# A transformer kernel on one core: in the feed-forward networks, the 512-column products of a gate and an up slab ahead of their 256-column ones, and four small moves beside it

**Profile.** The page is one execution under the profiler, slowest core; times in us unless marked ns, Lnnn a source line. Parts: engine busy times, 40 slices in busy tenths (PEclk is TensorE's granted clock), DMA queues, the critical chain, the costliest instruction groups (busy, mean ns, idle before and its releaser), DMA issues.

```text
span 961.2 us, 13438 instructions
## 1 busy us (share of the span) xinstructions
PE 953.2 (99%) x5418; PEld 827.7 (86%) x5418; DVE 740.0 (77%) x1145; ACT 544.8 (57%) x838; POOL 34.2 (4%) x58
## 2 busy tenths in 40 slices
PE   9999999999999999999999999999999999999997
PEld 7999989888888888888888888888888888888886
DVE  7799978788877767988678878766897678766563
ACT  6745553565455656665565454656776675454551
POOL 2000000020000001000000000001000100000000
PEclk9999999999999999999999999999999999999999
DMA  9877788498777753776467677763743266668511
GB/s 366 335 276 263 262 308 313 173 200 343 269 295 300 286 204 135 270 269 264 185 248 296 247 293 271 270 250 137 241 138 125 88 243 239 219 184 320 176 44 45
DMA packets 33151, 225.64 MB, mean 235 GB/s; under 512 B 4058, under 2 KB 4341, under 8 KB 6720
## 3 DMA queue, kind: packets, MB, share of 16 engines
q1 hardware_dynamic: 30960, 219.43, 61.8%
q0 software_dynamic: 1696, 5.08, 2.0%
q10 hardware_dynamic: 432, 0.26, 0.1%
HBM read 223.49 MB, written 1.26 MB: 234 GB/s over the span
## 4 chain that ended last, share of the span: by engine, by line
PE 93%; DVE 2%; DMA 2%; ACT 2%; SPq 0%; POOL 0%; issue 0%; DVEq 0%
PE psum L623 30%; PE psum L628 16%; PE psum L668 10%; PE psum L669 10%; PE psum L670 10%; PE psum L585 3%; PE psum L586 3%; PE psum L587 3%; DMA raw<-in_qk 2%; PE psum L888 2%; PE psum L740 1%; PE psum L739 1%; PE psum L741 1%; PE psum L320 1%; PE psum L956 1%; PE psum L601 0%
## 5 line engine op out<-in xcount | busy, mean ns | idle before, releaser
L512 DVE TENSOR_TENSOR low<-raw,high 128x2048 fp32r<-128x2048 f32 (+1 forms) x160 | 361.1, 2275 | 95.1 <-ACT high L506 95.0
L506 ACT ACTIVATE high<-raw 128x2048 fp32r<-128x2048 f32 (+1 forms) x160 | 299.9, 1897 | 15.1 <-DMA raw<-in_moba_qk 4.8
L623 PE MATMUL psum<-h_both,high 128*128 128x512 f32 x1272 | 305.3, 392 | 0.0
L623 PEld LDWEIGHTS psum<-h_both,high 128*128 128x128 f32 x1272 | 235.5, 188 | 48.2 <-issue 1.5
L628 PEld LDWEIGHTS psum<-h_both,low 128*128 128x128 f32 x1312 | 168.3, 191 | 6.4
L628 PE MATMUL psum<-h_both,low 128*128 128x256 f32 x1312 | 170.2, 283 | 0.0
L668 PE MATMUL psum<-high,y_hi 128*128 128x512 f32 x328 | 129.3, 394 | 0.0
L669 PE MATMUL psum<-low,y_hi 128*128 128x512 f32 x328 | 128.1, 391 | 0.0
L670 PE MATMUL psum<-high,y_lo 128*128 128x512 f32 x328 | 127.8, 390 | 0.0
L635 ACT ACTIVATE work_v<-psum 128x256 f32<-128x256 f32 x120 | 45.6, 383 | 142.2 <-PE psum L628 142.2
L521 DVE CUSTOM_DVE_ANT_0 raw<-raw,c_row 128x1024 f32<-128x1024 f32 x96 | 113.4, 1219 | 0.0
(11 more groups left out here) (195 smaller groups left out, 1033.6 us busy)
## 6 DMA issues: line engine op xcount, KB each, us to landing
raw<-in_gate_up SPq DMA_DIRECT2D x66, 1024.0 KB, 5.5
raw<-in_ada SPq DMA_DIRECT2D x48, 1024.0 KB, 4.9
raw<-in_down SPq DMA_DIRECT2D x33, 1024.0 KB, 4.9
raw<-in_mix SPq DMA_DIRECT2D x14, 1024.0 KB, 6.9
raw<-in_moba_qk SPq DMA_DIRECT2D x8, 1024.0 KB, 5.2
raw<-in_diff_qk SPq DMA_DIRECT2D x8, 1024.0 KB, 4.9
raw<-in_qk SPq DMA_DIRECT2D x4, 1024.0 KB, 16.2
raw<-in_branch SPq DMA_DIRECT2D x4, 1024.0 KB, 6.3
```

The lines of the kernel that those rows point to most:

```text
L506: nc.scalar.activation(high[n % N_HI][:, s], raw[i % N_RAW][:, s], ACT.Copy).then_inc(*rounded.up(n if key is None else key))
L512: nc.vector.tensor_tensor(low[i % N_RAW][:, s], raw[i % N_RAW][:, s], high[n % N_HI][:, s].bitcast(F32), ALU.subtract).then_inc(*rest.up(key))
L623: nc.tensor.matmul(o[:, :], a, h_both[:, k, :, :], start=k == 0, stop=False)
```

**Starting point.**

- median of 3 runs: 962.9 us
- the profiled execution, its own time: 962.54 us
- its span in the profile: 961.2 us
- PE busy: 953.2 us (99%)
- PEld (weight loads, beside PE): 827.7 us (86%)
- DVE (VectorE) busy: 740.0 us (77%)
- ACT (ScalarE) busy: 544.8 us (57%)
- POOL (GpSimd) busy: 34.2 us (4%)
- granted TensorE clock, share of full speed: 0.999
- DMA: 225.64 MB, 235 GB/s over the span

**Reference program.**

```python
def swiglu(h, w_gate_up, w_down):
    gu = jnp.einsum("bsd,df->bsf", h, w_gate_up)
    g, u = jnp.split(gu, 2, axis=-1)
    return jnp.einsum("bsf,fd->bsd", jax.nn.silu(g) * u, w_down)

x = x + rmsnorm(f, norm_ffn_post[l])          # f is the network's output
mod = (c_act @ ada_w[i] + ada_b[i])[:, None, :]   # shifts, scales and gates of a modulated layer
```

**Modification.** In groups 2 to 10 of each network the 32 wide products of the gate and the up slab come first, then the 32 narrow ones. `pe_both` is split in two for that, and group 1 and all other users of it keep the old order. Beside it: slab 1 of the stream (`v1`, 1) is rounded and subtracted in two halves, and PE waits for the first half and then, midway, for the second; the transposes of tile 0 at stage 1 stand three products later; and three `pool_gain` wait for the scaled halves of tile 1 (stages 1, 3 and 4) ahead of their first DMA.

```diff
         def pe_both(name, index, ready, alias=(), begun=False, at=(None, None)):
+            yield from pe_both_high(name, index, ready, begun, at)
+            yield from pe_both_low(name, index, alias)
+
+        def pe_both_high(name, index, ready, begun=False, at=(None, None)):
...
             yield from pe.wait_ge(rounded, n)
...
+        def pe_both_low(name, index, alias=()):
+            n = NUM[name, index]
+            wl = low[SLOT[n]][:, :].rearrange("p (k n) -> p k n", k=KC)
             yield from pe.wait_ge(rest, n)
...
-                    yield from pe.wait_ge(rest, n)
+                    yield from pe.wait_ge(rest, (1, "a") if n == 1 else n)
...
                 for k in range(kcs):
+                    if n == 1 and k == kcs // 2:
+                        yield from pe.wait_ge(rest, n)
...
             for g in range(1, FG):
-                yield from pe_both(gate_up, base * 2 * FG + g, h_ready(before), begun=g == 1)
+                gate, up = (gate_up, base * 2 * FG + g), (gate_up, base * 2 * FG + FG + g)
                 if g == 1:
+                    yield from pe_both(*gate, h_ready(before), begun=True)
                     yield from pe_turn_rows(f)
-                yield from pe_both(gate_up, base * 2 * FG + FG + g, h_ready(before), [("up", f)] if g == FG - 1 else [])
+                    yield from pe_both(*up, h_ready(before))
+                else:
+                    yield from pe_both_high(*gate, h_ready(before))
+                    yield from pe_both_high(*up, h_ready(before))
+                    yield from pe_both_low(*gate)
+                    yield from pe_both_low(*up, [("up", f)] if g == FG - 1 else [])
                 if g < FG - 2:
                     yield from pe_down(f, g - 1)
-            turn = {(1, 0, 1): lambda: pe_turn(behind, 0)} if behind != 5 else {}
+            hook = (1, 1, 1, 0) if behind == 1 else (1, 0, 1)
+            turn = {hook: lambda: pe_turn(behind, 0)} if behind != 5 else {}
...
+            for i, kind, m in act.items(1):
+                yield from act_round(1, 1, slice(0, SLAB // 2), (1, "a"))
+                yield from act_round(1, 1, slice(SLAB // 2, SLAB))
             yield from act_split(AHEAD)
...
+            for i, kind, m in dve.items(1):
+                yield from dve_rest(1, 1, slice(0, SLAB // 2), (1, "a"))
+                yield from dve_rest(1, 1, slice(SLAB // 2, SLAB))
             yield from dve_split(AHEAD)
...
             yield from pool_post_norm(1)
+            yield from pool.wait_ge(scaled, (1, NT - 1, 1))
             yield from pool_gain(0, 1, 0)
```

More of the change, by code:

```diff
@@ L608, in pe_both @@
             wh = high[n % N_HI][:, :].rearrange("p (k n) -> p k n", k=KC)
-            wl = low[SLOT[n]][:, :].rearrange("p (k n) -> p k n", k=KC)
             for j in range(2):
@@ L1701, in gpsimd @@
             yield from pool_post_norm(3)
+            yield from pool.wait_ge(scaled, (3, NT - 1, 1))
             yield from pool_gain(1, 0, 1)
@@ L1705, in gpsimd @@
             yield from pool_post_norm(4)
+            yield from pool.wait_ge(scaled, (4, NT - 1, 1))
             yield from pool_gain(1, 1, 2)
```

**After the run.** Slower: a run takes 0.52% more time than it did.

The changed kernel takes 967.79 us (median of 6 runs, 967.41 to 970.04), the kernel before 962.85 beside it (6 runs): ratio 1.0052, 95% interval 1.0041 to 1.0062. The profiled execution took 967.62 us, 5.08 more than the one of before.

A forecast was written before the change was run, and what follows sets the result against it. PE, busy 953.2 of 961.2 us, was taken as the bound. Terms 2.3 + 3.0 + 0.65 + 0.15 − 0.4 + 0 = 5.7 us on 962.54 gave 968.2, median 968.6; range 964.6 to 970.2.

The forecast's parts named there:

- The first wait: Group 10's up waits for the bank of group 9's up: join 0.61 late, 0.76 us per network, 2.3 in three.
- The two small terms: Added to a wait's lateness: 0.04 us for the signal and 0.11 for the later successor of a paused product.
- The second wait: Group 10's downs wait for `y_lo`, 1.34 late: 1.5 us each in networks 0 and 1, none in 2; 3.0 together.
- one of the two waits: Rival, 9 in 100: only one wait appears; 966.3 without the first, 965.6 with the first alone.
- The middle groups: Groups 2 to 8: a down slab behind each group leaves room, so PE waits nowhere and the added cost is 0.
- 4.9 us of room: Groups 2 to 8: up's first bank wanted at 13.0 us after the gate's narrow products start, join done at 8.08.
- PE's pace: Wide and narrow products keep 228 and 119 ns; nothing is lost at a passage between them, so regrouping gains 0.
- faster: Rival, 4 in 100: wide products run better in rows of 32, deciding from 35 ns per removed passage; 960.4.
- The transposes of stage 1: Moved back three products, 0.68 us; tile 1 becomes later, costing about 0.65 as the scaling has a trifle of room.
- 0.15 shows: VectorE's remainder makes the norm 0.15 us late: hidden at stage 1 by the moved transposes, paid at stage 3.
- GpSimd's waits: Keeping the DMA issue off the scaling gives 0.2 us at stage 1, 0.2 at stage 3, 0 at stage 4.
- The start: Slab 1 in halves starts 0.3 us earlier, but the `ck` wait grows from 0.4 to 0.7: net 0.

The follow-up runs named there:

- e1: The changed kernel without the small moves (halves of slab 1, later transposes, GpSimd's waits), so the regrouping of groups 2 to 10 alone: 967.83 us, ratio 1.005.
- e5: The kernel before with wide products first in groups 9 and 10 alone, small moves as before: 968.26 us, ratio 1.0056.
- e4: On top of e1, ScalarE and VectorE handle the next slab ahead of the gate's copies and joins in groups 2 to 10: 962.38 us, ratio 0.9995.
- e3: The kernel before with wide products first in groups 2 to 8 alone, groups 9 and 10 and small moves as before: 965.43 us, ratio 1.0025.
- e11: On top of e3, ScalarE and VectorE handle the next slab ahead of the gate's copies in group 8 alone: 962.64 us, ratio 0.9995.
- e12: The changed kernel with the transposes of tile 0 at stage 1 back at their old place: 967.58 us, ratio 1.0056.
- e7: The kernel before with slab 1 in halves alone: 962.88 us, ratio 1.0001.
- e6: The kernel before with GpSimd's three waits alone: 962.41 us, ratio 0.9995.
- e9: On top of e1, ScalarE and VectorE handle the next slab ahead of the gate's copies in group 9 alone: 967.75 us, ratio 1.005.
- e8: The kernel before, PE's order kept, with ScalarE and VectorE handling the next slab ahead of the gate's copies in groups 2 to 10: 962.72 us, ratio 0.9999.
- e2: The kernel before with the small moves alone (slab 1 in halves, later stage 1 transposes, GpSimd's three waits): 962.37 us, ratio 0.9996.

**Why the prediction was right, and where it was not.**

**The first wait.** Foreseen at the up of group 10 in each network, 0.76 each. Start to start it is 0.972 in place of 0.227, and the product after it follows in 0.31: 0.82 by the offsets, 2.46 in all against 2.3. The lateness is the foreseen 0.61: PE would have gone on at 345.32 + 3.65 = 348.97, and the join is done at 349.58. The two small terms were mis-sized: from there to PE's start it takes 0.14 where I had 0.04, and the successor comes 0.08 later where I had 0.11. That it comes from the rounding between SiLU and the up's copies is shown by e1, e5 and e4.

**The second wait.** Foreseen in networks 0 and 1 only, 1.5 each. It is 1.38 start to start and 0.08 at the next product, 1.51 by the offsets in network 1; network 2 has none. The place and the size are right, and the rival "one of the two waits" falls, but the size is partly luck. In network 0 PE is ready for the last down at 357.28 + 5.47 = 362.75, and `y_lo` is done at 363.98: 1.23 late where I had 1.34, as the up's joins of group 10 take 0.75 there and not the 0.86 of before. The 0.14 in place of 0.04 makes up for it.

**The middle groups.** "4.9 us of room" is true of the banks: no wait there in any trace. "The added cost is 0 there" holds in the changed kernel, but the reason was incomplete: I asked only whether PE waits inside group 2 to 8, and not what group 8 hands on to 9 and 10. e3 pays 2.5 us for that, and e11 shows the origin.

**PE's pace.** Foreseen 0, measured 0.020 us less in each group: 0.42 in the 21 groups 2 to 8 of the changed kernel. In e4, where no wait disturbs it, the offset falls by 0.18 over groups 2 to 10 of each network, 0.54 in 27 groups. 32 wide products take 334.23 to 341.49 in the changed kernel, 32 narrow ones 353.45 to 357.28, 7.26 + 3.83 = 11.09 against 2 x (3.65 + 1.91) = 11.12 from the earlier trace rows; by the offsets the gain is 20 ns a group, 10 ns for each passage that went, hardly more than the rounding of such rows. "Nothing is lost at a passage" was too strong for rows of two decimals; the rival "faster" wanted 35 ns.

**The transposes of stage 1.** Costed at 0.65, measured 0.68 at tile 1 (0.41 to 1.09) less 0.09 at tile 0. The reason that I gave for what they hide, a norm late by 0.15, hardly showed. The first tiny sum of the norm is late as worked out, 3.78 behind the down where the earlier trace rows have 3.64:

```profile
367.90 0.15 DVE L358 SCALAR_TENSOR_TENSOR stat<-stat 128x1 f32<-128x1 f32 x1
```

The step that failed is the next one, that "0.15 shows": PE's own products behind the pause are 0.08 late as well, and at the transposes of tile 0 there is left 0.04 in e1 (0.365 behind the product before, 0.320 before the change) and 0.01 at stage 3 of the changed kernel (0.327). Where the 0.35 stands at tile 0 of stage 1, the gap is 0.69 in e12 with the new order and 0.67 in e7 with the old one: 0.02 for the late norm.

**GpSimd's waits.** −0.2 and −0.2, as foreseen, in e6. The scaling at stage 1 runs for 0.88 in the changed kernel, with the transfer's issue behind it:

```profile
381.66 0.88 DVE L369 TENSOR_SCALAR work<-x_res,stat 128x512 f32<-128x512 f32 x2 [0.66 <-POOL stat L364]
...
382.97 0.97 POOL L486 DMA_DIRECT2D gain_dram<-gain_col  x1 [1.34 <-DVE work L369]
```

The Trainium skill ("SBUF — State Buffer", section "Who interferes with whom") has VectorE in its two-port mode and GpSimd exclude each other: whichever comes first blocks the other for its whole instruction. By that rule the wait would have given back 1.0 at each stage; 0.2 were measured, so for a DMA issue on GpSimd, taken as one instruction of 1.05 us, these traces do not bear it out. The scalings of the kernel before say more (22 instructions; shortest, median and longest in ns):

```profile
L369 DVE TENSOR_SCALAR work<-x_res,stat x22: 479/486/790, 6.6 to 777.6; 128x512 f32<-128x512 f32 x22
```

At 378.62 and at 667.59 the first of the two instructions takes 0.49 beside the issue, as anywhere else, and only the second takes 0.79. Whether that one ran slower throughout or stood still for 0.3 the rows do not tell.

**The start.** Foreseen "net 0" with a `ck` wait of 0.7. It is 1.38, and the changed kernel is 0.33 late behind it. These 0.33 are those of the landing of `in_qk`, which this execution has at 23.68 and the one of before at 23.35:

```profile
23.68 1.91 ACT L506 ACTIVATE high<-raw 128x2048 fp32r<-128x2048 f32 x1 [2.78 <-DMA raw<-in_qk]
```

In all 14 traces the product that waits for `ck` starts 21.78 or 21.79 behind this row, whenever PE reached slab 1: the landing sets it. The row begins between 23.35 and 24.04, also where the start of the program is untouched (e6 24.04). It is scatter of one execution, and e7 has no difference in its median.

**What I did not foresee** are the 0.35 us at stage 3. With them the sum is 2.46 + 3.0 + 0.6 − 0.35 − 0.4 − 0.42 = 4.9, without the start, against 4.94 between the medians. The prediction had 5.7: it lacked the 0.35 and the 0.42, had 0.15 and 0.05 too many at the norms, and 0.16 too little in the first wait.

**What to carry to other kernels.**

When products are regrouped so that a unit's results come earlier but the helpers' orders stay, count from the moment that starts the helpers' chain to each product that waits for its end; the banks and the last consumer are the places to check, and a wait is paid where no other work (here a down slab) stands in between. Ask of a stretch with room not only whether PE waits in it, but also how late it leaves the helpers for the stretch behind. A filler between two links of a chain should go ahead of the chain, and in every group whose lateness the next one inherits: in group 9 alone it moved the wait by 16 products and saved little, as group 8 was still late (e9), while group 8 alone was enough where 9 and 10 kept the old order (e11).

**What the runs showed of the hardware that I had not expected.**

- **A delay of 0.35 us on VectorE that moves with a small edit far ahead of it.** A sum over one column (L358) starts 1.22 us behind the engine's last work, 0.87 in the same place otherwise. In the changed kernel it is at stage 1, tile 0, while stage 3 is free of it:

```profile
371.40 0.16 DVE L358 SCALAR_TENSOR_TENSOR stat<-stat 128x1 f32<-128x1 f32 x1 [1.22 <-ACT work_v L352]
...
671.40 0.16 DVE L358 SCALAR_TENSOR_TENSOR stat<-stat 128x1 f32<-128x1 f32 x1 [0.86 <-ACT work_v L352]
```

  In the ten traces without the halves of slab 1 (the one of before, e1, e3 to e6, e8 to e11) it is VectorE's instruction 831, counted from 0; in the four with them (the changed kernel, e2, e7, e12), which have one VectorE instruction more near the start, it is instruction 447, 384 earlier. That the count of instructions sets the place is a guess, as the halves also change ScalarE's and PE's rows. The cause was not tried and stays open; a small edit near the start can move such a delay to or from a place that PE waits for.
- **A transfer's issue on GpSimd delays VectorE by 0.3 and does not hold it for the whole 1.05:** the two scalings take 1.19 beside it and 0.88 without (e6), all of it in the second one.
- **Passages between 512 and 256 columns** cost about 10 ns each on PE, seen in their sum: 0.54 us for 54 of them in e4.
